# First loads, first projections and down weights of a hybrid encoder block, reordered as a whole

## The diff under test

- x tiles get six buffers and the eight chunks of w_in one each. The first queue issues gcol and the identity, x tiles 0 to 3, all eight chunks, x tiles 4 to 7 and on; parameters and positions go on ScalarE's queue, the other constants on GpSimd's.
- VectorE forms the powers (PW) behind its casts of w_in and no longer ahead of the first scaling. For group 0 it does the two rotations first, then the scaling of group 1, then the input factors (ncraw, bbar), which stood ahead of all these.
- TensorE runs group 0 chunk by chunk over six banks (four of u, q of c = 0 and k), and the order of its turns of the next group's tiles is another.
- ScalarE writes its squares to a tile of their own (sqj) and, in the groups with q, k and v, spreads them between its copies. VectorE makes the next tables between its two copies of turned tiles.
- All 22 down weights are loaded in the up projection; the last four have space of their own. The down projection waits per token tile for the last activation that it reads. The final norm and the stores of y go in halves of 512 columns.

```diff
+NXT = 6
...
     w_in_bf = pj.alloc("w_in_bf", [128, 8, 1280], BF16)
-    wst = pj.pair("wst", [128, 1280], F32) + Area(nc, 180.25, 190.25).pair("wst_", [128, 1280], F32)
-    xts = pj.pair("xt", [128, D], F32, 4)
+    wst = Area(nc, 55.5, 87.5).pair("wst", [128, 1280], F32, 6) + Area(nc, 180.25, 190.25).pair("wst_", [128, 1280], F32)
+    xts = pj.pair("xt", [128, D], F32, NXT)
+    sqj = pj.alloc("sqj", [128, D], BF16)
...
-    NPRE = 18
-    wdn = ff.pair("wdn", [128, D], BF16, NPRE)
+    wdn = ff.pair("wdn", [128, D], BF16, 18)
+    wdn += Area(nc, 9.5, 17.5).pair("wdn_", [128, D], BF16, 4)
     fd = Area(nc, 173.5, 207.8)
-    wdn += fd.pair("wdnl", [128, D], BF16, NPAIR - NPRE)
...
-        pe.wait_ge(dve_done, dve_at("rmat"))
+        pe.wait_ge(dve_done, dve_at("ident"))
...
             rows = 128 if c == 0 else 32
             src = qst[g % 2][:, 0, 0:nn] if c == 0 else kst[g % 2][:, 0:nn]
             pr = place["r", g, c] = f_bank("dve", "rtb", g, c)
+            if g == 0:
+                pe.wait_ge(dve_done, dve_at("rmat"))
             pe.wait_ge(act_done, act_at("q", g, c))
             pe.matmul(pr[0:rows, 0:nn], rmat[:, 0:rows], src, start=True, stop=True).then_inc(pe_done, pe_up("r", g, c))
...
-            if nn:
-
+            if g == 0:
+                for c in range(4):
+                    place["u", 0, c] = f_bank("act", "u", 0, c)
                 for c in (0, 4):
-                    pf = place["q", g, c] = f_bank("dve", "rta", g, c)
+                    place["q", 0, c] = f_bank("dve", "rta", 0, c)
+                pe.wait_ge(act_done, act_at("hT", 0, 2))
+                pe.wait_ge(dve_done, dve_at("hT", 0, 3))
+                for k in range(8):
+                    if k % 2:
+                        pe.wait_ge(dve_done, dve_at("w_in", k))
+                    else:
+                        pe.wait_ge(act_done, act_at("w_in", k))
+                    for c in range(4):
+                        ins = pe.matmul(place["u", 0, c][:], w_in_bf[:, k, 768 + c * 128:896 + c * 128], hT[:, k, :],
+                                        start=(k == 0), stop=(k == 7))
+                        if k == 7:
+                            ins.then_inc(pe_done, pe_up("u", 0, c))
+                    for c in (0, 4):
+                        ins = pe.matmul(place["q", 0, c][:], w_in_bf[:, k, c * 128:(c + 1) * 128], hT[:, k, :],
+                                        start=(k == 0), stop=(k == 7))
+                        if k == 7:
+                            ins.then_inc(pe_done, pe_up("q", 0, c))
+                rotated(0, 0)
+            else:
+                if nn:
+                    for c in (0, 4):
+                        pf = place["q", g, c] = f_bank("dve", "rta", g, c)
+                        for k in range(8):
+                            ins = pe.matmul(pf[:, 0:nn], w_in_bf[:, k, c * 128:(c + 1) * 128], hT[:, k, 0:nn],
+                                            start=(k == 0), stop=(k == 7))
+                        ins.then_inc(pe_done, pe_up("q", g, c))
+                for c in range(4):
+                    pf = place["u", g, c] = f_bank("act", "u", g, c)
                     for k in range(8):
-                        if g == 0 and c == 0:
-                            if k == 0:
-                                pe.wait_ge(act_done, act_at("hT", 0, 2))
-                                pe.wait_ge(dve_done, dve_at("hT", 0, 3))
-                            if k % 2:
-                                pe.wait_ge(dve_done, dve_at("w_in", k))
-                            else:
-                                pe.wait_ge(act_done, act_at("w_in", k))
-                        ins = pe.matmul(pf[:, 0:nn], w_in_bf[:, k, c * 128:(c + 1) * 128], hT[:, k, 0:nn],
-                                        start=(k == 0), stop=(k == 7))
-                    ins.then_inc(pe_done, pe_up("q", g, c))
-            for c in range(4):
-                pf = place["u", g, c] = f_bank("act", "u", g, c)
-                for k in range(8):
-                    ins = pe.matmul(pf[:], w_in_bf[:, k, 768 + c * 128:896 + c * 128], hT[:, k, :], start=(k == 0),
-                                    stop=(k == 7))
-                ins.then_inc(pe_done, pe_up("u", g, c))
-                if nn and c < 2:
-                    rotated(g, 4 * c)
-                if g < 7 and (c >= 2 or not nn):
-                    turned_tile(g + 1, c)
+                        ins = pe.matmul(pf[:], w_in_bf[:, k, 768 + c * 128:896 + c * 128], hT[:, k, :], start=(k == 0),
+                                        stop=(k == 7))
+                    ins.then_inc(pe_done, pe_up("u", g, c))
+                    if nn and c < 2:
+                        rotated(g, 4 * c)
+                    if nn:
+                        if c:
+                            turned_tile(g + 1, (2, 3, 0)[c - 1])
+                    elif g < 7:
...
                         ins = pe.matmul(pf[:, 0:nn], w_in_bf[:, k, c * 128:(c + 1) * 128], hT[:, k, 0:nn],
                                         start=(k == 0), stop=(k == 7))
                     ins.then_inc(pe_done, pe_up("q", g, c))
-                    if c < 3:
-                        turned_tile(g + 1, c - 1)
+                    if g == 0:
+                        if c == 1:
+                            rotated(0, 4)
+                        else:
+                            turned_tile(1, c)
+                    if g and c == 1:
+                        turned_tile(g + 1, 1)
                 for j in range(qkv_tiles(g)):
                     pf = place["v", g, j] = f_bank("act", "v", g, j)
                     for k in range(8):
                         ins = pe.matmul(pf[:, 0:128], hT[:, k, j * 128:(j + 1) * 128], w_in_bf[:, k, 640:768],
                                         start=(k == 0), stop=(k == 7))
                     ins.then_inc(pe_done, pe_up("v", g, j))
+            if g == 0:
+                turned_tile(1, 0)
+                turned_tile(1, 1)
...
-        pe.wait_ge(pool_done, pool_at("actT", NPAIR - 1, NT - 1))
-        pe.wait_ge(wdn_in, 16 * NPRE)
+        pe.wait_ge(wdn_in, 16 * NPAIR)
         for n in range(16):
+            pe.wait_ge(pool_done, pool_at("actT", NPAIR - 1, (n * 128 + 127) // TW))
             for hf in range(2):
                 pf = place["dn", n, hf] = f_bank("dve", "x2", n, hf)
                 for p in range(NPAIR):
-                    if n == 0 and hf == 0 and p == NPRE:
-                        pe.wait_ge(wdn_late, 16 * (NPAIR - NPRE))
                     ins = pe.matmul(pf[:], actT[:, p, n * 128:(n + 1) * 128], wdn[p][:, hf * 512:(hf + 1) * 512],
...
 
         v.memset(epsc[:], EPS).then_inc(dve_done, dve_up("epsc"))
         v.memset(onec[:], 1.0).then_inc(dve_done, dve_up("onec"))
-        v.wait_ge(const_in, 16 * 7)
+        v.wait_ge(first_in, 32)
         v.tensor_copy(out=ident[:], in_=ident_f[:]).then_inc(dve_done, dve_up("ident"))
-        v.tensor_copy(out=rmat[:], in_=rmat_f[:]).then_inc(dve_done, dve_up("rmat"))
-        v.wait_ge(mask_in, 16)
-        v.tensor_copy(out=msk[:], in_=msk_f[:]).then_inc(dve_done, dve_up("msk"))
...
-        v.wait_ge(pos_in, 16)
+        v.wait_ge(pos_in, 32)
...
-        v.memset(PW[:, 0, :, 0:1], 1.0).then_inc(dve_done, dve_up("pw00"))
-        v.memset(PW[:, 1, :, 0:1], 0.0).then_inc(dve_done, dve_up("pw01"))
-        v.tensor_copy(out=PW[:, 0, :, 1], in_=P(P_LR)).then_inc(dve_done, dve_up("pw10"))
-        v.tensor_copy(out=PW[:, 1, :, 1], in_=P(P_LI)).then_inc(dve_done, dve_up("pw", 1))
-        pwt = [hTs[1][:, k, :].bitcast(F32) for k in range(4)]
...
+        def powers():
+            v.memset(PW[:, 0, :, 0:1], 1.0).then_inc(dve_done, dve_up("pw00"))
+            v.memset(PW[:, 1, :, 0:1], 0.0).then_inc(dve_done, dve_up("pw01"))
+            v.tensor_copy(out=PW[:, 0, :, 1], in_=P(P_LR)).then_inc(dve_done, dve_up("pw10"))
+            v.tensor_copy(out=PW[:, 1, :, 1], in_=P(P_LI)).then_inc(dve_done, dve_up("pw", 1))
+            pwt = [hTs[1][:, k, :].bitcast(F32) for k in range(4)]
...
-                ts(hbs[j][:], xts[j][:], nst[:, 2, 4 * g + j:4 * g + j + 1], None, MUL, ALU.bypass, "hb", g, j)
+                ts(hbs[j][:], xts[(4 * g + j) % NXT][:], nst[:, 2, 4 * g + j:4 * g + j + 1], None, MUL, ALU.bypass, "hb", g, j)
...
         odd_transposed(0, 1)
         odd_transposed(0, 3)
         for kc in (1, 3, 5, 7):
-            v.wait_ge(wst_in[kc % 4], 16 * (kc // 4 + 1))
-            ts(w_in_bf[:, kc, :], wst[kc % 4][:], gcol[:, 4 + kc:5 + kc], None, MUL, ALU.bypass, "w_in", kc)
-        v.wait_ge(b_in, 64)
-        v.wait_ge(act_done, act_at("w_in", 6))
-        after("w_in", 7)
-        ts(ncraw[:], ncraw[:], -1.0, None, MUL, ALU.bypass, "ncraw")
-
...
-        tt(v3(bbar[:, 1, :]), t2, t3, ADD, "bbar")
+            v.wait_ge(wst_in[kc], 16)
+            ts(w_in_bf[:, kc, :], wst[kc][:], gcol[:, 4 + kc:5 + kc], None, MUL, ALU.bypass, "w_in", kc)
+        v.wait_ge(const_in, 16 * 5)
```

(233 more changed lines are left out.)

30 lines of the change are left out of this document (4 added, 26 removed).

## The computation

```python
def reference(x, ...):                       # x (4, 4096, 1024) float32
    h = rms_norm(x, norm_mix_g)
    proj = h @ w_in                          # 1024 -> 512 q, 128 k, 128 v, 512 u
    q, k, v, u = split(proj)
    q, k = partial_rope(q, pos), partial_rope(k, pos)
    attn = window_attention(q, k, v, sink)   # 8 heads of 64, 2 key heads, +-128 tokens
    ys = s5_bidirectional(u, ...)            # 32 groups of 16 channels, 64 complex states each
    ys = gelu(ys); ys = ys * sigmoid(ys @ w_glu)
    mixed = concat([rms_norm(attn, norm_attn_g), rms_norm(ys, norm_ssm_g)])
    x = x + mixed @ w_out
    up = depthwise_conv(rms_norm(x, norm_ffn_g) @ w_up, conv_w, conv_b)   # 1024 -> 2 x 2816, width 3
    gate, val = split(up)
    x = x + (silu(gate) * val) @ w_down      # 2816 -> 1024
    return rms_norm(x, norm_final_g)
```

## Where the time went without the edit

| | us |
|---|---|
| median of 3 runs | 1084.7 (1079.98 to 1085.75) |
| the profiled execution, its own time | 1084.73 |
| its span on the slowest core (core 3) | 1083.2; the other cores 1069.5 to 1079.2 |
| TensorE (PE) busy | 839.0 (77%) |
| VectorE (DVE) busy | 772.7 (71%) |
| ScalarE (ACT) busy | 543.2 (50%) |
| GpSimd (POOL) busy | 196.2 (18%) |
| chain that ended last | PE 59%, DVE 15%, ACT 11%, issue 9%, DMA 3% |

### One profiled run, no edit

One profiled execution on the slowest core, in us unless ns is written; L12 is line 12 of the kernel. 1 busy time (PEld: TensorE's weight loads), 2 busy tenths in 40 slices (PEclk: granted clock), 3 DMA queues, 4 the chain that ended last, 5 costly groups with the idle time before them and its releaser, 6 DMA issues.

```text
span 1083.2 us, 18265 instructions; the slowest of 8 cores (1069.5 to 1083.2 us)
## 1 busy us (share of the span) xinstructions
PE 839.0 (77%) x5894; PEld 455.4 (42%) x5894; DVE 772.7 (71%) x1296; ACT 543.2 (50%) x937; POOL 196.2 (18%) x208
## 2 busy tenths in 40 slices
PE   0378887644663437677786899999999998899997
PEld 0134444333453323333333455555555554344443
DVE  4477776889999926677776699999999996133233
ACT  3245545467475323577775566666666664111011
POOL 0001000002011003100000144444444433000000
PEclk9789998856767768799989899999999999899999
DMA  6534356360633882933332044333333332133333
GB/s 204 168 124 136 113 150 175 94 89 1 151 77 48 173 185 90 173 119 118 118 118 85 14 59 58 52 53 53 53 52 54 54 47 62 26 113 112 117 117 116
DMA packets 70428, 106.21 MB, mean 98 GB/s; under 512 B 10080, under 2 KB 50272, under 8 KB 70336
## 3 DMA queue, kind: packets, MB, share of 16 engines
q1 hardware_dynamic: 39680, 73.71, 25.1%
q0 software_dynamic: 30656, 31.34, 15.8%
HBM read 94.40 MB, written 29.50 MB: 114 GB/s over the span
## 4 chain that ended last, share of the span: by engine, by line
PE 59%; DVE 15%; ACT 11%; issue 9%; DMA 3%; SPq 1%; POOL 1%; DVEq 0%; ACTq 0%; POOLq 0%
PE wide L694 29%; PE wide L706 14%; DVE mm L728 5%; PE wide L394 3%; PE wide L646 3%; ACT PT L1171 2%; PE wide L405 2%; ACT hb L1171 2%; DVE x1t L734 2%; DVE mm L989 2%; PE psb L355 2%; DMA xt<-x 1%; ACT h2b L1171 1%; PE wide L540 1%; PE wide L616 1%
## 5 line engine op out<-in xcount | busy, mean ns | idle before, releaser
L694 PE MATMUL wide<-h2T,wub 128*128 128x412 bf16 (+1 forms) x1760 | 310.9, 339 | 1.6 <-ACT h2T L1171 1.6
L734 DVE SCALAR_TENSOR_TENSOR cv<-wide,cw,cv 128x410 f32<-128x410 f32 (+1 forms) x440 | 282.3, 644 | 33.9 <-ACT cv L1171 9.5
L694 PEld LDWEIGHTS wide<-h2T,wub 128*128 128x128 bf16 x1760 | 171.5, 98 | 140.8 <-issue 4.9
L1171 ACT ACTIVATE cv<-wide,cb,cw 128x410 f32<-128x410 f32 (+1 forms) x220 | 152.4, 693 | 111.9 <-PE wide L694 111.8
L1524 POOL TENSOR_TENSOR actT<-cv,cv 128x410 bf16<-128x410 f32 (+1 forms) x110 | 116.0, 1055 | 178.3 <-ACT cv L1171 140.4
L706 PE MATMUL wide<-wdn,actT 128*128 128x512 bf16 x576 | 133.4, 387 | 4.1 <-POOL actT L1524 4.1
L728 DVE TENSOR_TENSOR x<-wide,x1r 128x512 f32<-128x512 f32 x32 | 21.9, 691 | 110.3 <-DMA x1r<-x_scr 71.2
L706 PEld LDWEIGHTS wide<-wdn,actT 128*128 128x128 bf16 x576 | 57.2, 99 | 75.5 <-issue 10.2
L394 PE MATMUL wide<-hT,w_in_bf 128*128 128x512 bf16 x256 | 65.1, 402 | 7.1 <-DVE rta L728 3.6
L1171 ACT ACTIVATE stat<-stat 128x1 f32<-128x1 f32 x16 | 3.2, 203 | 114.5 <-DVE stat L731 114.5
L355 PE MATMUL psb<-ident,hb 128*128 128x128 bf16 x256 | 22.0, 238 | 48.2 <-DVE hb L731 38.6
(11 more groups left out here) (172 smaller groups left out, 1279.5 us busy)
## 6 DMA issues: line engine op xcount, KB each, us to landing
xt<-x SPq DMA_DIRECT2D x32, 512.0 KB, 7.3
wub<-w_up POOLq DMA_DIRECT2D x22, 512.0 KB, 8.8
xc<-x SPq DMA_DIRECT2D x17, 512.0 KB, 4.0
x_scr<-x1t POOLq DMA_DIRECT2D x17, 512.0 KB, 4.8
x1r<-x_scr SPq DMA_DIRECT2D x16, 512.0 KB, 4.2
y<-yo SPq DMA_DIRECT2D x16, 512.0 KB, 2.9
wst<-w_in SPq DMA_DIRECT2D x8, 640.0 KB, 10.9
wdn<-w_down POOLq DMA_DIRECT2D x18, 256.0 KB, 5.9
```

The source lines that it names most:

```text
L694: ins = pe.matmul(pf[:, 0:n + 2], wub[(p // 2) % 2 * 2 + gv][:, k, p % 2 * 128:p % 2 * 128 + 128], h2T[:, k, 1 + t0:3 + t0 + n], start=(k ...
L734: v.scalar_tensor_tensor(out=out, in0=a, scalar=s, in1=b, op0=op0, op1=op1).then_inc(dve_done, dve_up(*key))
L1171: a.activation(out=out, in_=in_, func=func, **how).then_inc(act_done, act_up(*key))
```

## Forecast, written ahead of the run

The prediction took the kernel to be bound by a chain running through waits, in stages that follow each other. It summed 18 + 6 + 3 + 7 = 34 us off 1084.7, so 1051 us, range 1040 to 1067.

## Timing with the edit

The edit saved 3.1% of the run time.

| | before | after |
|---|---|---|
| median of four executions | 1083.36 us (1079.98 to 1085.75) | 1049.94 us (1046.94 to 1050.51, and one of 1153.94) |
| ratio, 95% interval | | 0.9685 (0.9643 to 0.9726) |
| span of the profiled execution, slowest core | 1083.2 us | 1045.4 us (core 1) |
| PE busy | 839.0 | 827.6 |
| DVE busy | 772.7 | 775.2 |

A forecast was written before the change was run, and what follows sets the result against it.

The forecast's parts named there:

- The start: 18 us were forecast: Start: without load-queue waits, group 1's x tiles land near 38 us and its first product comes at 62 us; 18 us removed.
- the one that had the first scaling come earlier: Start: the powers leave the path to the first scaling; casts and 48 products of group 0 are done near 42 us.
- way to the slower side: VectorE holds every group back 3 us, late parameters delay the first scaling: 34 us given back, 1086 us; slower: chance 0.03.
- From the end of group 0's products to group 1's first product 20 us were forecast: Start: about 20 us, against 18.7 from scaling to first product before, with rotations ahead, factors inside and the clock still rising.
- The loop: 9 us were forecast: Later groups: 6 us from copies of turned tiles and 3 us from group 5's scaling.
- the one of 6 us: Later groups: ScalarE's copy of a turned tile costs TensorE 1.86 us; three alike, about 6 us, go with earlier copies, spread squares.
- The term of 3 us for the scaling of group 5: Later groups: the 3.98 us that group 5's scaling costs behind late squares should mostly go, 3 us.
- The down projection: 7 us were forecast: Down projection: waits of 4.11 us for the last activation and 3.13 us for late weights both go, 7 us.
- The final norm in halves: under 1 us was forecast: Kernel's end: the tail in halves gives under 1 us.

## Review

### Why the prediction was right in its total and wrong in its parts

The prediction was 1051 us, the kernel took 1049.94 us (ratio to before 0.9685, 0.9643 to 0.9726). The waits it named were the right places, but its sizes were off by 2 to 8 us in the three stages that count, and the errors cancelled; that the total is right to 1 us is luck. By the marks of TensorE the lead is 11.0 us at group 1's v products, grows by 13.3 up to the last u product, by 1.8 up to the end of the up projection and by 9.2 in the down projection; forecast were 18, 9, nothing and 7.

The main cause, outright: TensorE no longer waits for x tiles of group 1 that were held in the load queue, for work of VectorE and ScalarE that four squares in one piece held up in every later group, and for the last activation and the last weights ahead of the down projection. With the old order of the loop in groups 1 to 7 put back alone, the kernel lost 15.7 us (ratio 0.983); with the old load order and its four x buffers put back alone 10.4 us (0.9781); with the old loads and waits of the down projection put back alone 7.4 us in the traces, 8.0 by the medians (0.9788). Added up they are about the 34 us of the whole, but not so exactly that a remainder can be read from them: the ratios alone give 37 us, and at the last u product the first two cost 19.0 and 12.5 us, together more than the lead of 24.3 us there.

- **The start: 18 us were forecast, 9.6 came** (group 1's first product at 80.22 us before, 70.59 after). That the x tiles of group 1 had been held in the load queue was right: with the old load order back, the wait for x tiles returned (13.0 us from 43.55) and 10.4 us were lost. The step that failed is the one that had the first scaling come earlier since the powers leave VectorE's path. It started at 30.86 us, at 30.60 before, so group 0's products ended at 49.5 us and not near 42. The frequencies, 0.5 KB, were issued last on ScalarE's queue at 2.94 us and landed 14.13 us later, beside x tiles and w_in in full stream; VectorE idled 11.16 us for them. With positions and frequencies issued ahead of the x tiles the first scaling started at 23.72 us, 6.9 us earlier than before, group 0's products ended at 42.7 us on that run's slowest core, and the kernel took 1042.96 us (ratio 0.9622), 6.8 us less. The prediction had named late parameters only as its way to the slower side, and priced them at nothing in the sum.
- **From the end of group 0's products to group 1's first product 20 us were forecast; it took 21.1** (49.50 to 70.59 us). The size was right, and the order of the work on VectorE: rotations, scaling, factors and a piece of Mc stand ahead of the copy that TensorE needs. As far as the trace tells, it is the main reason why group 1 gives back 6 of the 16.9 us that group 0 leads by. Some 2.2 us of the 6 are clock: behind these waits group 1's first 16 products ran at a granted clock of 0.50 and took 5.84 us, before they took 3.61 at 1.00.
- **The rotations ahead of the scaling gained nothing.** VectorE waited 3.30 us for q's copy although the sums of group 1 were ready. With the scaling put first it ran in that gap, group 1's v products came 3.0 us earlier, and the kernel took 1045.79 us (ratio 0.9658, 0.9637 to 0.9678, which overlaps the change's).
- **The loop: 9 us were forecast, 13.3 came by the marks**, and 15.7 were lost with its old order. The mis-sized term is the one of 6 us that counted only TensorE's waits for a turned tile (three of 1.86 us): the period went from 23.4 to 19.9 us, so 3.5 us went in each group. What set the pace lay one step further back: ScalarE did four squares in one piece behind its copies, and VectorE's reciprocal, which heads its work of a group, waited for their root, as ScalarE's next copy of q did; which of the two carries more was not taken apart. With only the squares put back into one piece the reciprocal waited 5.32 us instead of 1.83, the period was 23.4 us again, and 12.7 us were lost. The chain of the kernel before shows these squares (3.36 us from 81.33 and again from 104.68). With the squares spread, TensorE is busy 60 of 60 us in these groups: the loop is bound by its products. The term of 3 us for the scaling of group 5 mostly failed: that wait went from 3.98 to 2.44 us, and the like wait one group later from 3.14 to 3.75, so 0.9 us came.
- **The down projection: 7 us were forecast** from waits of 4.11 and 3.13 us. Right in mechanism, since both waits stood in line on the engine that is busy to the end, but small in size: a core's stretch from the last up product to the last down product went from 163.4 to 153.1 us, 10.3 us. On the slowest cores the waits gave 5.6 of it (one of 1.60 us stayed), and 4.7 us came from the clock, for which the sum had no term: behind the old waits the granted clock was 0.50 and 40 products took 4.7 us more than at 1.00.
- **The final norm in halves: under 1 us was forecast, nothing came.** From TensorE's last product to the span's end it is 8 us in both.

The Trainium skill, "DMA: Bandwidth & Descriptors", section "Issuing engines are not separate DMA queues", says that loads of several engines run on the same DMA engines and that issuing from several saves only the time to issue. The trace agrees: the five loads on ScalarE's queue take 0.4 to 0.5 us each to issue, and the last one 14.1 us to land, where it took 2.3 us when it was issued first on the queue of the x tiles. The Trainium skill, same page, section "Queues, rings and completion order", says that a DMA engine takes turns between queues packet by packet. With 720 packets on ScalarE's queue beside the x tiles that could be what made the last one late, but no run here tests it.

What stays open: the lead grows by 3.2 us between the last u product and attention and shrinks by 1.1 up to the up projection's start. Only the medians show it. On single cores the stage of the scans went either way, and no run took it apart. The new chunk-by-chunk order of group 0 and the move of the powers were not undone by themselves, so what they give is not shown.

### What to carry to other kernels

Read a wait back to the head of the queue that is late: the engine that TensorE waits for may itself stand behind a small root or reciprocal whose inputs another engine makes in one block at the end of its turn; spreading that block between copies that the engine had to wait for anyway cost nothing here. When loads are brought forward, look at every small load that the first computation needs and issue it ahead of the large ones; another queue did not carry it past them here. Count for each wait on the busiest engine also what the granted clock does behind it: here two waits of 7.2 us in all cost 4.7 us more on the products that followed. Before putting an operation first in an in-order queue, compare when its inputs are there with those of its neighbour.

### What the runs showed of the hardware

A load of 0.5 KB took 14.1 us to land when it was issued fifth on ScalarE's queue beside loads that streamed at 241 to 334 GB/s, and 2.3 us ahead of them. The 64 KB of the identity took 3.5 us when issued second, behind a load of 6 KB, and 7.3 us when issued fourth, with 256 KB of positions ahead of it too. A function table's load on ScalarE took 1.28 us in every trace here. Before the change, behind two waits of TensorE of 4.11 and 3.13 us the granted clock was 0.50, the lower of its two levels, and 18 products of 512 columns took 5.73 and 6.19 us where they take 4.05 at 1.00; with one wait of 1.60 us it stayed at 1.00. The second drop came on five of the eight cores only.
